# Hybrid decoder step on eight cores: the beginning reordered, the recurrent state on VectorE, and the MLP weight chunks stored in bf16 four per period

**Profiler page.** How to read it: one execution, slowest core, us unless ns; L and a number is a source line. 1 busy time by engine, 2 the same in 40 slices (tenths; PEclk the granted TensorE clock), 3 DMA queues, 4 the chain that set the end, 5 groups by cost and what they waited for, 6 DMA issues and landing times.

```text
span 1702.3 us, 28284 instructions; the slowest of 8 cores (1674.3 to 1702.3 us)
## 1 busy us (share of the span) xinstructions
PE 1518.4 (89%) x8427; PEld 715.2 (42%) x8427; DVE 825.3 (48%) x1641; ACT 802.5 (47%) x1864; POOL 117.5 (7%) x156
## 2 busy tenths in 40 slices
PE   4676687574899999999999999999999988899998
PEld 2333233221344444444444444444444544444444
DVE  2145454231285437653565446553755276755223
ACT  3353354341255636463655456454565354444224
POOL 2001100010000000000010001000010003310000
PEclk9797789777899999999999999999999999999999
DMA  8852199998766555755575548654854467656331
GB/s 199 142 154 50 20 193 226 139 218 111 253 211 202 164 172 172 245 167 160 171 241 190 174 162 254 195 171 146 266 191 140 134 183 235 197 168 199 136 124 62
DMA packets 131792, 295.34 MB, mean 173 GB/s; under 512 B 67616, under 2 KB 93216, under 8 KB 105760
## 3 DMA queue, kind: packets, MB, share of 16 engines
q1 hardware_dynamic: 123136, 267.85, 51.2%
q0 software_dynamic: 8512, 25.69, 11.0%
HBM read 258.36 MB, written 48.63 MB: 180 GB/s over the span
## 4 chain that ended last, share of the span: by engine, by line
PE 75%; DMA 9%; ACT 6%; issue 4%; DVE 4%; SPq 2%; POOL 0%; ACTq 0%; DVEq 0%; POOLq 0%
PE pb L582 34%; PE pb L718 23%; PE pb L589 10%; DMA wbf<-s_wr 7%; ACT s_rl L998 2%; PE pb L598 1%; SPq L1667 1%; DVE s_xnb L1113 1%; ACT s_Pr L956 1%; PE pb L651 1%; PE pb L699 1%; ACT s_junk L848 1%; PE pb L835 1%; PE pb L610 1%; DMA s_SGR<-st 1%
## 5 line engine op out<-in xcount | busy, mean ns | idle before, releaser
L718 PE MATMUL pb<-s_wr,s_aT 128*128 128x512 bf16 x2048 | 477.3, 386 | 41.7 <-DMA s_wr<-wall 17.9
L582 PE MATMUL pb<-s_hnT,s_wr 128*128 128x512 bf16 x2048 | 469.3, 383 | 2.0 <-ACT s_hnT L875 1.5
L1121 DVE TENSOR_TENSOR s_xres<-pb,s_xres 128x512 f32<-128x512 f32 x320 | 219.2, 690 | 331.4 <-PE pb L718 218.8
L718 PEld LDWEIGHTS pb<-s_wr,s_aT 128*128 128x128 bf16 x2048 | 196.6, 99 | 287.7 <-issue 79.3
L582 PEld LDWEIGHTS pb<-s_hnT,s_wr 128*128 128x128 bf16 x2048 | 195.4, 98 | 235.3 <-issue 19.6
L998 ACT ACTIVATE s_rl<-pb 128x512 bf16<-128x512 f32 x256 | 152.2, 594 | 165.2 <-PE pb L582 162.7
L582 PE MATMUL pb<-s_XN,s_wr 128*128 128x512 bf16 x952 | 209.4, 381 | 1.1 <-DVE s_XN L1156 1.1
L1004 ACT ACTIVATE s_aT<-s_rl 128x512 bf16<-128x512 bf16 x256 | 161.2, 630 | 25.8 <-ACT s_rl L998 0.8
L582 PEld LDWEIGHTS pb<-s_XN,s_wr 128*128 128x128 bf16 x952 | 93.4, 98 | 113.8 <-issue 3.7
L848 ACT ACTIVATE s_junk<-s_xres 128x1024 bf16<-128x1024 f32 x69 | 72.8, 1056 | 116.2 <-DVE s_xres L1121 88.7
L589 PE MATMUL pb<-s_wr,s_omT 128*128 128x512 bf16 x512 | 120.4, 396 | 3.9 <-ACT s_omT L987 3.8
(11 more groups left out here) (211 smaller groups left out, 1411.8 us busy)
## 6 DMA issues: line engine op xcount, KB each, us to landing
s_wr<-wbf SPq DMA_DIRECT2D x156, 1024.0 KB, 5.7
s_xres<-x SPq DMA_DIRECT2D x60, 512.0 KB, 7.6
s_wr<-wall POOLq DMA_DIRECT2D x23, 1024.0 KB, 18.7
wbf<-s_wr SPq DMA_DIRECT2D x23, 1024.0 KB, 15.7
y<-s_xres SPq DMA_DIRECT2D x32, 512.0 KB, 4.9
s_SGR<-st SPq DMA_DIRECT2D x16, 256.0 KB, 4.7
ss<-s_SGR SPq DMA_DIRECT2D x16, 256.0 KB, 3.4
s_wr<-wbf SPq DMA_DIRECT2D x6, 512.0 KB, 4.7
```

The lines of the kernel that those rows point to most:

```text
L582: m = pe.matmul(PB[b][:, :], lhsT=W[:, k, col:col + 128], rhs=rhs[:, k, :], start=(k == 0), stop=(k == 7))
L718: m = pe.matmul(PB[b][:, :], lhsT=aT[:, f, j * 128:(j + 1) * 128], rhs=W[:, f, :], start=(f == 0), stop=(f == 7))
L1121: dve.tensor_tensor(out=h, in0=PB[b][:, :], in1=h, op=ALU.add).then_inc(s("free%d" % b), 1)
```

**Timings so far.**

- median of 3 runs: 1705.11 us (1695.37 to 1902.44)
- profiled execution: 1703.32 us; span of its slowest core 1702.3 us
- spans of the 8 cores: 1674.3 to 1702.3 us
- busy PE / DVE / ACT / POOL: 1518.4 / 825.3 / 802.5 / 117.5 us
- DMA: 295.34 MB, mean 173 GB/s

**Task.**

```
def _layer(h, ...):
    xn = _rmsnorm(h, ln_mix)
    zq, zf, zi, zg, sq, sk, sv = _split(xn @ w_in)      # 512 x5, 128, 128 columns
    o_hg, S_new = _hgrn2(zq, zf, zi, zg, lb, hg_norm, S0)
    o_swa = _swa_prompt(q, k, v, sinks)                 # window of 128 keys, sink softmax
    h = h + jnp.concatenate([o_hg, o_swa], axis=-1) @ w_out
    u = _rmsnorm(h, ln_mlp) @ w_up                      # 1024 -> 4096
    h = h + jnp.square(jax.nn.relu(u)) @ w_down
    return h, S_new, k_buf, v_buf

def step(S, xs):                                        # HGRN2 recurrence, by chunk
    o_n = jnp.einsum('bhtd,bhdv->bhtv', qt_n, S)
    S = dec_n[..., None] * S + jnp.einsum('bhsd,bhsv->bhdv', ke_n, v_n)
    return S, o_n

y = _rmsnorm(h, ln_final)       # for the prompt and for the decode tokens
```

**Patch.** The prologue's plan is rewritten: projections of group 1 stand between the attention tiles of group 0, and the gates of group 1 are computed in the prologue instead of in period 0. All six ring slots serve from the start, since the float32 gate scratch of group 1 moves from the last slot into xres 4 and 5. An MLP chunk (8 to 23) is stored only in the period that STORE_AT gives, four in each of periods 0 to 3, and is cast from float32 again until then. Stores of the projection chunks are issued no earlier than the first zi. The recurrent state is kept without its last decay, and both the update and the decay run on VectorE, not on GpSimd. The evictions of sq of groups 0 and 1 move from ScalarE to VectorE. The preparation of constants moves behind the first norms, and the loads of x come ahead of the small constants.

```diff
-EARLY = tuple(range(8, 24))
+STORE_AT = {cid: (cid - 8) // 2 if cid < 16 else (cid - 16) % 4 for cid in range(8, NCH)}
...
-        ev += [(at - 8 + j, ("n1a", 0, j)), (at - 8 + j + 0.2, ("n1s", 0, j)), (at - 8 + j + 0.4, ("n1b", 0, j))]
-    ev += [(at - 3, ("xload", 1, j)) for j in range(G)]
-    pos = at
-    for kind, g in (("zf", 0), ("zq", 0), ("zf", 1), ("zq", 1), ("zg", 0), ("zg", 1)):
-        for h in range(4):
-            ev.append((pos, (kind, g, h)))
-            pos += STEP
-        if (kind, g) == ("zq", 0):
-            for j in range(G):
-                ev += [(pos - 0.4 + 0.1 * j, ("n1a", 1, j)), (pos - 0.37 + 0.1 * j, ("n1s", 1, j)),
-                       (pos - 0.34 + 0.1 * j, ("n1b", 1, j))]
-    e = pos
-    ev += gate_items(0, e + 0.5, 3.2, (0.0, 0.7, 2.0, 3.9))
-    for i in range(4):
-        ev.append((pos, ("sq", 0, i)))
-        pos += STEP
-    ev.append((pos, ("sk", 0, 0)))
-    pos += STEP
-    for i in range(4):
-        ev += [(pos, ("zi", 0, i)), (pos + STEP, ("sv", 0, i))]
-        pos += STEP + 0.45
-    b = e + 15.2
+        ev += [(at - 8 + j, ("n1a", 0, j)), (at - 8 + j + 0.2, ("n1s", 0, j)), (at - 8 + j + 1.5, ("n1b", 0, j))]
+    ev.append((at - 3, ("lb",)))
+    ev += [(at - 2, ("xload", 1, j)) for j in range(G)]
+
+    def steps(kind, g, times):
+        for i, o in enumerate(times):
+            ev.append((at + o, (kind, g, i)))
+            if kind == "zi":
+                ev.append((at + o + 1.8, ("sv", g, i)))
+
+    def row(first, n):
+        return [first + STEP * i for i in range(n)]
+
+    steps("zf", 0, row(0, 4))
+    steps("zq", 0, row(8, 4))
     for j in range(G):
-        t = b + 14.0 * j
-        ev += att_items(0, j, t, ATT0)
-        o = t + 12.8
+        o = at + 11.0 + 2.2 * j
+        ev += [(o, ("n1a", 1, j)), (o + 1.6, ("n1s", 1, j)), (o + 3.1 if j < G - 1 else at + 22.0, ("n1b", 1, j))]
+    ev += gate_items(0, at + 15.5, 3.2, (0.0, 0.7, 2.0, 3.9))
+    steps("zf", 1, row(22.5, 4))
+    steps("sq", 0, row(29.5, 4))
+    steps("sk", 0, (36.4,))
+    steps("zi", 0, (39.2, 42.4, 45.4, 48.4))
+    steps("zg", 0, (50.2, 52.2, 54.0, 55.8))
+    steps("zq", 1, (64.0, 67.0, 70.0, 74.5))
+    steps("sq", 1, (77.0, 80.0, 83.0, 86.0))
+    steps("sk", 1, (89.0,))
+    steps("zi", 1, (98.0, 101.0, 110.0, 112.2))
+    for j, b in enumerate((38.0, 57.0, 75.0, 93.0)):
+        late = {"ho": 58.0, "pv": 59.5} if j == 0 else {}
+        ev += [(at + late.get(t[0], o), t) for o, t in att_items(0, j, b, ATT0)]
+    for j, o in enumerate((93.0, 104.0, 114.8, 118.6)):
+        o += at
         ev += [(o, ("out", 0, j, 0)), (o + STEP, ("out", 0, j, 1)), (o + 4.3, ("n2a", 0, j)), (o + 6.2, ("n2s", 0, j)),
-               (o + 7.4, ("n2b", 0, j))]
-    p3 = b + 2.4
-    for kind, n in (("sq", 4), ("sk", 1), ("zi", 4)):
-        for i in range(n):
-            ev.append((p3, (kind, 1, i)))
-            p3 += 6.6
-    end = b + 42 + 12.8 + 2 * STEP
-    for i in range(4):
-        ev.append((end + 0.3 * i, ("sv", 1, i)))
-    return ev, end + 5.0
+               (o + 9.4, ("n2b", 0, j))]
+    ev += gate_items(1, at + 96.5, 4.6, (0.0, 1.1, 2.6, 4.4))
+    steps("zg", 1, row(122.3, 4))
+    return ev, at + 129.0
...
-        a0, step = (9.8, 11.1) if p == 0 else (2.4, 13.3)
         for j in range(G):
-            ev += att_items(p + 1, j, at + a0 + step * j, ATT)
-    if p == 0:
-        ev += gate_items(1, at + 0.4, 2.0, (0.0, 1.1, 2.2, 3.3))
+            ev += att_items(p + 1, j, at + 2.4 + 13.3 * j, ATT)
...
-            keep = epoch != 0 or cid in EARLY
+            keep = cid < 8 or epoch >= STORE_AT[cid]
...
-    free = [(i, None) for i in range(NSLOT - 1)]
+    free = [(i, None) for i in range(NSLOT)]
...
+    late = []
...
-            new.append(("wst", starts[i]))
-        if t == ("gm", 1, 3):
-            free.append((NSLOT - 1, None))
+            late.append(("wst", starts[i]))
+        if t == ("zi", 0, 0) or t[0] not in ("zf", "zq", "sq", "sk") or t[1] > 1:
+            if any(x == ("zi", 0, 0) for x in new):
+                new += late
+                late.clear()
...
-    take = carver(WR[NSLOT - 1])
-    sgB = [take([512], F32) for _ in range(4)]
+    sgB = [xres[4 + h // 2][:, (h % 2) * 512:(h % 2 + 1) * 512] for h in range(4)]
...
-            elif k == "sq" and t[1] < 2:
-                g, h = t[1:]
-                evict((t, "o"), ("qsT", g, h), qsT[g][:, h, :])
...
-                act.wait_ge(*on(("state", g, j)))
...
-                    act.wait_ge(*full((("sv", 1, 3), "o")))
+                    act.wait_ge(*full((("zg", 1, 3), "o")))
...
-            elif k == "sq" and t[1] > 1:
+            elif k == "sq":
...
-                if tile_before(g, j):
-                    dve.wait_ge(*on(("omH",) + tile_before(g, j)))
-                    dve.wait_ge(*on(("state",) + tile_before(g, j)))
                 dve.wait_ge(*full((t, "P")))
                 b, n = banks[(t, "P")]
-                dve.tensor_tensor(out=Pd[:, :], in0=PB[b][:, :], in1=Sst[:, :], op=ALU.add).then_inc(s("free%d" % b), 1)
-                C.put(("Pd", g, j), "free%d" % b, n)
+                if tile_before(g, j):
+                    g0, j0 = tile_before(g, j)
+                    dve.wait_ge(*on(("S_bf", g0, j0)))
+                    for h in range(4):
+                        hs = slice(h * 128, (h + 1) * 128)
+                        m = dve.scalar_tensor_tensor(out=Sst[:, hs], in0=Sst[:, hs], scalar=decP[g0 % 2][:, h * 4 + j0:h * 4 + j0 + 1],
+                                                     in1=PB[b][:, hs], op0=ALU.mult, op1=ALU.add)
+                else:
+                    dve.wait_ge(*on(("dec", g, 3)))
+                    m = dve.tensor_copy(out=Sst[:, :], in_=PB[b][:, :])
+                m.then_inc(s("free%d" % b), 1)
+                C.put(("state", g, j), "free%d" % b, n)
+                dve.wait_ge(*on(("state", g, j)))
+                dve.wait_ge(*full((t, "O")))
+                now = Sst if (g, j) == (NG - 1, 3) else S_bf
+                dve.tensor_tensor(out=now.rearrange("p (h v) -> p h v", h=4), in0=Sst.rearrange("p (h v) -> p h v", h=4),
+                                  in1=decP[g % 2].rearrange("p (h j) -> p h j", h=4)[:, :, j].unsqueeze(2).broadcast_to(
+                                      [128, 4, 128]), op=ALU.mult).then_inc(s("S_bf"), 1)
+                C.at(("S_bf", g, j), "S_bf")
...
-                        pool.wait_ge(*on(("stage", 0, 1)))
+                        pool.wait_ge(*on(("stage", 0, 2)))
...
-            elif k == "hs":
-                g, j = t[1:]
-                pool.wait_ge(*on(("dec", g, 3)))
-                pool.wait_ge(*on(("Pd", g, j)))
-                pool.tensor_tensor(out=Sst[:, :].rearrange("p (h v) -> p h v", h=4), in0=Pd[:, :].rearrange("p (h v) -> p h v", h=4),
-                                   in1=decP[g % 2].rearrange("p (h j) -> p h j", h=4)[:, :, j].unsqueeze(2).broadcast_to(
-                                       [128, 4, 128]), op=ALU.mult).then_inc(s("state"), 1)
-                C.at(("state", g, j), "state")
-                pool.wait_ge(*on(("state", g, j)))
-                pool.wait_ge(*full((t, "O")))
-                pool.tensor_copy(out=S_bf[:, :], in_=Sst[:, :]).then_inc(s("S_bf"), 1)
-                C.at(("S_bf", g, j), "S_bf")
...
-        for dst, src in ((lbl, lbl_d), (hgn, hgn_d), (sinkb, sinkb_d), (sinkS, sinkS_d)):
-            sp.dma_start(out=dst, in_=src).then_inc(s("cst"), 16)
...
+        for dst, src in ((lbl, lbl_d), (hgn, hgn_d), (sinkb, sinkb_d), (sinkS, sinkS_d)):
+            sp.dma_start(out=dst, in_=src).then_inc(s("cst"), 16)
...
-                    holder[i] = ("normed", "n1", g, j)
+                    holder[i] = ("gated", 1, 3) if first and i < 6 else ("normed", "n1", g, j)
```

More of the change, by code:

```diff
@@ L420, in build_program @@
     kt_tok = sb("kt_tok", [512], BF16)
-    Pd = sb("Pd", [512], F32)
-    lnv = Pd
+    lnv = sb("lnv", [512], F32)
     sqn = sb("sqn", [512], BF16)
@@ L861, in evict @@
             C.put(event, "free%d" % b, n)
[L863 to L868, removed]
+        act.wait_ge(s("const"), 2)
+        act.activation(out=junk3[:, 0:1], in_=epsc[:, :], func=AF.Ln)
         for t in plan:
             k = t[0]
-            if k == "n2b":
+            if k == "lb":
+                act.wait_ge(*on("dl"))
+                act.activation(out=lb[:, :], in_=dl[:, :], func=AF.Sigmoid).then_inc(s("lb"), 1)
+                C.at("lb", "lb")
+            elif k == "n2b":
                 g, j = t[1:]
@@ L918, in act_program @@
                 act.wait_ge(*on(("sg", g, h)))
+                if (g, h) == (0, 0):
+                    act.wait_ge(*on("bfm"))
                 if (g, h) not in heads[:2]:
@@ L933, in act_program @@
                 act.wait_ge(*on(("Eb", g, h)))
+                if g > 1 and h == 0:
+                    act.wait_ge(*on(("state", g - 1, 0)))
                 act.copy(out=decP[g % 2][:, h * 4:(h + 1) * 4],
@@ L1122, in add_rows @@
```

(38 more changed lines are left out.)

**Forecast.** The prediction took TensorE to set the pace late in the run, so only the beginning could gain. Its terms: 1705 - 60 (period 0) - 35 (prologue) + 15 (stalls from casting again) = 1625 us, range 1575 to 1673.

**Outcome.** New time over old: 0.9716, so faster.

| | before | after |
|---|---|---|
| median | 1705.08 us (1695.37 to 1902.44, 4 runs) | 1654.84 us (1650.83 to 1727.71, 4 runs) |
| profiled execution; span of its slowest core | 1703.32; 1702.3 us | 1650.83; 1649.8 us |

The ratio is 0.9716, 95% interval 0.966 to 0.9772: 50 us less. The ratios in this document compare undisturbed runs alone; the highest times in the ranges are of runs in which the cores of one die ran slower at a lower granted clock.

A forecast was written before the change was run, and what follows sets the result against it.

The forecast's parts named there:

- What bounds the kernel: Late in the run, 432 to 600 us: TensorE sets the pace, busy 165.51 of 168 us, and nothing there gets shorter.
- Period 0, forecast 60 us: Period 0: twelve fewer stores relieve the full DMA of about 40 us; 60 us back, 50 of 71 idle, 10 clock.
- The prologue, forecast 35 us: Attention of group 0, 120 to 218 us: group 1's projections fill most of 35 idle us and lift the clock; 35 us.
- The state on VectorE, forecast zero: Recurrent state moved to VectorE: not on a path that ends last, since PE is full later; zero.
- The price of casting again in periods 1 to 3, forecast 15 us: Periods 1 to 3: 12, 8 and 4 chunks cast instead of copied, 4 us more each, plus stores; 15 us of stalls.
- The way to the other side: Casts wait behind copies and stores; periods 1 to 3 stall 35 us each, the beginning gives 80; about 1730 us.
- a ring of slots that covers too little: Part of the 1730 us case: six slots cover too little while casts wait, so periods 1 to 3 stall.

**Why the prediction was right in its direction and 30 us too low.**

The main cause of the 50 us is the rewritten beginning; the spread stores moved far more time than that, but gave nearly all of it back. With all chunks stored in period 0 under the new beginning the kernel took 1663.97 us against 1705.08 before, so some 41 us of the 50 came without any spreading. With the spreading alone, in the old kernel, it took 1698.35 us: 7 us (8 by its ratio of 0.9953). The state on VectorE alone gave 1705.37 us: nothing. What is called the beginning here is a bundle: the order of the prologue, the gates of group 1 moved out of period 0, six ring slots from the start, the evictions of sq on VectorE and the later constants. Which of them gives how much of the 41 us was not tried. The forecast was 1625 us; measured were 1654.84 us, inside the range of 1575 to 1673.

- What bounds the kernel. That TensorE is full late in the run, so that only the beginning can gain, was right: periods 3 and 4 take 178 us in both kernels, and in a period of 178 us TensorE is busy for 176.3.
- Period 0, forecast 60 us, of it 50 idle and 10 clock. It took 245 us before and 180 after (medians over the cores), so 65 us, and the mechanism was right: slots held by stores that had not landed (on the slowest core before, stores of 40, 15, 24 and 37 us follow each other in the chain of waits). The spreading alone brought it to 190 us. Without the spreading, under the new beginning, it was at 224, so the rest of the change gives some 21 us here as well, which the forecast had not seen. Two things could do it, and neither was isolated: the gates of group 1 no longer stand in this period, and the sixth slot no longer waits for them. On the slowest cores 16 us are clock: TensorE's busy time for the period fell from 192.7 to 176.4 us when the granted clock rose from 0.85 to 0.99 (1.00 is 2.4 GHz, and 1.2 GHz is the other level).
- The prologue, forecast 35 us, gave 24: the first MLP starts at 190 instead of 214 us. On the slowest cores idle time of TensorE fell by 16 us and its busy time by 6. The step that failed is that group 1's projections would fill most of the 35 us that TensorE idled during the attention of group 0. They fill some between the attention tiles, but of 63 us still idle before the first MLP 28 fall behind 60 us, among the attention tiles, as the rows of after show (windows of one core). Another 15 fall between 40 and 60 us, where the norms of group 1 and the gates of group 0 run one after another on ScalarE and VectorE and the granted clock is 0.56.

```profile
40.00:60.00 20.00, 4.52 (x35) 3.07 (x35) 12.61 (x16) 13.22 (x27) 0.00 (x0) 0.56 1.06 154
60.00:100.00 40.00, 36.53 (x220) 17.70 (x218) 19.64 (x47) 22.58 (x47) 0.53 (x1) 0.96 0.75 213
100.00:140.00 40.00, 30.09 (x167) 13.41 (x168) 23.46 (x68) 21.61 (x55) 1.06 (x2) 0.83 0.32 66
140.00:192.00 52.00, 37.46 (x208) 18.01 (x206) 30.67 (x61) 30.34 (x68) 2.64 (x5) 0.87 0.49 97
```

- The state on VectorE, forecast zero: right. Alone in the old kernel it measured a ratio of 0.9999 (0.9967 to 1.0031).
- The price of casting again in periods 1 to 3, forecast 15 us, was 44: 20 in period 1, 24 in period 2, none in period 3. This is the largest miss. The forecast compared the sum of DMA work with the length of a period (187 of 200 us in period 1) and let it fit. That sum was itself too high, since it took a share of 0.63 over 200 us as its base, 126 us, where a steady period before has 0.59 of 178, 105 us; measured were 0.80 of 198 us, 158 us. It did fit, and 20 us were lost all the same. What failed is the step from a share to a stall: the casts come in a burst when a period begins, and what is issued into the burst lands late.
- In period 1 these are the x tiles of the next group but one. They land after some 30 us instead of 7, and ScalarE waits 24 to 28 us for them on every core. VectorE waits for ScalarE's root, and its additions that free the PSUM banks for TensorE stand behind that. Leaving the four stores out of period 1 changed nothing there (198 us), and casting nothing again made it 178, so the casts alone are the cause.
- In period 2 it is so on two cores only, at a cost of 6 us. On the six others the two first DMA transposes of normed rows take 42 to 54 us to land instead of 8 to 11, and the second holds SyncE's queue for 26 to 31 us, in front of stores and copies of weights (on the two others none of them holds it for more than 3.5 us). Casting nothing made period 2 178 us too. That these transposes cost most of the 24 us is read from the traces; no run changed them alone, or the stores of this period alone.
- Planning the norms of those tiles later together with their transposes (the first by 18 units of the plan, the last by 1.5) took period 2 from 202 to 180 us with the same transfers, and the transposes then held the queue for 3.1 us at most. In period 1 that did not suffice: it took 194 us, since a DMA transpose now took up to 46 us to land among the casts and VectorE waited for its buffer.
- The way to the other side, stalls of 35 us in each of three periods and 1730 us in all, did not come. It had the right periods, and it named a ring of slots that covers too little. In period 1 TensorE has no listed wait for a weight chunk. In period 2 the ring did run short on the six slower cores, where TensorE waited 6 to 12 us in all for chunks; on the slowest core the stores and the copy that it waited for came behind the held queue.

The Trainium skill, DMA: Bandwidth & Descriptors, section SWDGE vs HWDGE vs iDMA, says that a cast during a DMA has to be issued from GpSimd, and that these transfers and SyncE's run on the same engines. The trace agrees with the sharing: from 385 to 430 us the casting queue holds 69.6% of the sixteen engines and SyncE's queue 25.5%, and the tiles of the latter are the late ones. The Trainium skill, DMA: Bandwidth & Descriptors, section Queues, rings and completion order, says that each engine takes turns between the queues that have work, a packet at a time. No run here shows the turns themselves.

**What to carry to other kernels.**

Work of DMA that is taken out of a full stretch and put into stretches that look free by their mean share can cost there what it gave: look at which transfer an in-order engine will wait for, and how long that one takes to land in the burst. Before moving the bytes, try to move the consumer: planning four norms with their transposes later in each of two periods was worth more (1654.84 to 1628.52 us) than spreading twelve stores (7 us alone). Look at more than one core: here two periods with nearly the same price lost it in two ways, and in one of them the cores differed. Judge the parts of a large change one by one in each period, since parts of 55 and -43 us can hide behind a total of 8.

**What the runs showed of the hardware that had not been expected.**

- The DMA transpose of one 128x1024 bf16 row block, issued into a crowd of casts, took 41.65 us to land; over a steady period of the kernel before, four such issues landed after 3.4 us in the median. Its issue can hold the queue of the issuing engine as well. In period 2 of the changed kernel it did so on six of the 8 cores, for 26 to 31 us each; on the two others it held the queue for 3.5 us at most. The load, the store and the copies behind it started late (timeline of SyncE, slowest core):

```profile
628.42 27.78 SPq L1668 DMA_TRANSPOSE s_XN<-s_xnb  x1
```

- Eight casts and eight stores in one period cost 37 us in one arrangement, and twelve casts with eight stores 20 us in another. The count of transfers alone does not set the price.
- Mean DMA shares of 0.80 and 0.85 over a period go with 20 and more microseconds of stall, and one of 0.81 with 2 us in the kernel with the later norms.
